# A hybrid transformer block: a new order of the first tiles and modulation sums, and the last token block's final down chunks in two column quarters

## The edit

Opening: the hi and lo splits of the first two weight chunks are cut in two pieces, by the feature tiles that are ready first and those that come later; the products of a feature tile are issued by kind (hi by hi, lo weight by hi, then hi weight by lo h), not tile by tile; VectorE makes the first two h_full tiles itself; the last modulation row of the scale half goes directly to TensorE; fewer constant matmuls stand between. End: for the last token block, chunks 10 and 11 are run over 256 output columns at a time, the right quarter into a bank of its own, which is gated, added and squared by itself.

```diff
                 pool.tensor_scalar(h_full[kt % 4][:], x_T[:, kt, :], amp1[:, kt:kt + 1], shift1[:, kt:kt + 1],
                                    ALU.mult, ALU.add).then_inc(h_full_made, 1)
 
-            for kt in FIRST_KTS[0]:
+            for kt in range(2, 5):
                 hidden_full(kt)
             for j, n in enumerate(("lam_q1", "lam_k1", "lam_q2", "lam_k2")):
                 pool.dma_start(lamv[:, j, :], a[n].to_broadcast([P, DH])).then_inc(small_in, 16)
...
                 pool.wait_ge(x2_sq, b + 1)
                 pool.tensor_tensor(ms_n[:, b:b + 1], ms_n[:, b:b + 1], ms_h[:, b:b + 1], ALU.add).then_inc(pool_seq, 1)
                 pool.wait_ge(pool_seq, 9 + b)
+                if b == NBLK - 1:
+                    pool.wait_ge(x2_sq, NBLK + 1)
+                    pool.tensor_tensor(ms_n[:, b:b + 1], ms_n[:, b:b + 1], ms_q, ALU.add).then_inc(pool_seq, 1)
+                    pool.wait_ge(pool_seq, 10 + b)
                 pool.tensor_tensor(rs_n[:, b:b + 1], ms_n[:, b:b + 1], half[:, 0:1], ALU.pow).then_inc(rstd2, 1)
...
 
             pe.wait_ge(cols_ready, 2)
 
-            def direct(q, k):
-
+            def direct(q, k, gs=(0, 1), last=False):
+
+                n = len(FIRST_KTS[q])
                 dst, w = (sum_ps, SUM_W) if q == 0 else (last_ps, P)
                 pe.wait_ge(ada1_in[q][k], 16)
-                for g in range(2):
-                    for m in range(len(FIRST_KTS[q])):
+                for g in gs:
+                    for m in range(n):
                         pe.matmul(dst[g][:, m, :], ada1[q][k][:, g, m * P:(m + 1) * P],
-                                  c_act[:, k:k + 1].to_broadcast([P, w]), start=k == 0 and m == 0, stop=False)
+                                  c_act[:, k:k + 1].to_broadcast([P, w]), start=k == 0 and m == 0,
+                                  stop=last and m == n - 1)
 
             def keep_busy(n):
...
                     mm = pe.transpose(xt_bank(kt)[:, r * P:(r + 1) * P], x_nat[:, r, kt * P:(kt + 1) * P], ident[:])
                 mm.then_inc(xt_made, 1)
 
-            def mod_part(q):
+            def add_up(q, g, last=True):
 
                 n = len(FIRST_KTS[q])
                 dst, w = (sum_ps, SUM_W) if q == 0 else (last_ps, P)
-                pe.wait_ge(ada1_added, [KT - 2, 2 * KT - 3][q])
-                for g in range(2):
-                    for m in range(n):
-                        mm = pe.matmul(dst[g][:, m, :], ada1_sum[q][:, g, m * P:(m + 1) * P], ones[:, 0:w],
-                                       start=False, stop=m == n - 1)
-                mm.then_inc(mod1_made, 1)
+                for m in range(n):
+                    mm = pe.matmul(dst[g][:, m, :], ada1_sum[q][:, g, m * P:(m + 1) * P], ones[:, 0:w],
+                                   start=False, stop=last and m == n - 1)
+                return mm
 
             def query_part(t, kts):
...
                 if KT - 1 in kts:
                     mm.then_inc(tile_made[t % 2], 1)
 
+            def hi_hi(kt):
+
+                pe.wait_ge(h_hi_made, kt + 1)
+                for t in range(2):
+                    pe.matmul(query_ps[t][:], w_hi[0][:, kt, t * P:(t + 1) * P], h_hi[:, kt, :], start=kt == 0, stop=False)
+
+            def hi_lo(kt):
+
+                for t in range(2):
+                    pe.matmul(query_ps[t][:], w_lo[0][:, kt, t * P:(t + 1) * P], h_hi[:, kt, :], start=False, stop=False)
+
+            def lo_hi(kt):
+
+                pe.wait_ge(h_ready, kt + 1)
+                for t in range(2):
+                    mm = pe.matmul(query_ps[t][:], w_hi[0][:, kt, t * P:(t + 1) * P], h_lo[:, kt, :],
+                                   start=False, stop=kt == KT - 1)
+                    if kt == KT - 1:
+                        mm.then_inc(tile_made[t], 1)
+
             for kt in range(KT):
                 turn_x(kt)
             pe.wait_ge(xt_read, 1)
-            keep_busy(4)
-            mod_part(0)
-            keep_busy(3)
-            chunk_ready(0)
+            keep_busy(2)
+            pe.wait_ge(ada1_added, KT - 3)
+            add_up(0, 1, last=False)
+            direct(0, KT - 1, gs=(1,), last=True)
+            pe.wait_ge(ada1_added, KT - 2)
+            add_up(0, 0).then_inc(mod1_made, 1)
+            keep_busy(2)
+            pe.wait_ge(first_hi, 1)
+            for kt in range(0, 3):
+                hi_hi(kt)
+            pe.wait_ge(first_lo, 1)
+            for kt in range(0, 3):
+                hi_lo(kt)
+            for kt in range(3, 5):
+                hi_hi(kt)
+                hi_lo(kt)
             for kt in FIRST_KTS[0]:
-                for t in range(2):
-                    query_part(t, (kt,))
+                lo_hi(kt)
             pe.wait_ge(xt_read, KT)
             direct(1, 0)
-            pe.wait_ge(first_split, 1)
+            pe.wait_ge(first_lo, 2)
             query_part(2, FIRST_KTS[0])
+            query_part(3, range(0, 4))
+            pe.wait_ge(ada1_added, 2 * KT - 3)
+            add_up(1, 0)
+            add_up(1, 1).then_inc(mod1_made, 1)
+            query_part(3, range(4, 5))
+            chunk_ready(0)
+            hi_hi(5)
+            hi_lo(5)
+            hi_hi(6)
+            hi_lo(6)
+            lo_hi(5)
+            hi_hi(7)
+            hi_lo(7)
+            lo_hi(6)
+            lo_hi(7)
             chunk_ready(1)
-            query_part(3, range(0, 4))
-            mod_part(1)
-            query_part(3, range(4, 5))
-            for kt in FIRST_KTS[1]:
-                for t in range(2):
-                    query_part(t, (kt,))
             for t in range(2, 4):
                 query_part(t, FIRST_KTS[1])
             s = chunk_ready(2)
...
             down(10, 0)
             down(10, 1)
             chunk_ready(CH_DN + 11)
-            for b in range(NBLK):
+            for b in range(NBLK - 1):
                 if b >= 2:
                     down(10, b)
                 down(11, b).then_inc(dn_made, 1)
+
+            def last_quarter(q, bank):
+
+                blk, w = slice((NBLK - 1) * P, NBLK * P), slice(q * QW, (q + 1) * QW)
+                for c in (10, 11):
+                    s = (CH_DN + c) % 2
+                    k0, k1 = DN_KTS[c]
+                    for k in range(k0, k1):
+                        wh, wl = t_hi[s][:, k - k0, w], t_lo[s][:, k - k0, w]
+                        start, stop = q == 1 and c == 10 and k == k0, c == 11 and k == k1 - 1
+                        pe.matmul(bank[:, 0:QW], f_hi[:, k, blk], wh, start=start, stop=False)
+                        pe.matmul(bank[:, 0:QW], f_hi[:, k, blk], wl, start=False, stop=False)
+                        mm = pe.matmul(bank[:, 0:QW], f_lo[:, k, blk], wh, start=False, stop=stop)
+                return mm
+
+            last_quarter(0, second_ps[NBLK - 1]).then_inc(dn_made, 1)
+            last_quarter(1, first_ps[0]).then_inc(dn_made, 1)
 
 
         @block.scalar
...
 
             for kt in range(KT):
                 copy_x(kt)
-            make_hi(0, None)
+            def hi_part(n, q, done):
+
+                act.wait_ge(w_loaded[n], 16)
+                k0, k1 = FIRST_KTS[q][0], FIRST_KTS[q][-1] + 1
+                act.activation(w_hi[n][:, k0:k1, :], w_raw[n][:, k0:k1, :], ACT.Copy).then_inc(done, 1)
+
+            hi_part(0, 0, first_hi)
             act.wait_ge(xt_read, KT)
             act.wait_ge(amp_ready, 1)
             for kt in FIRST_KTS[0]:
                 hidden_hi(kt)
-                if kt == 2:
-                    make_hi(1, None)
+            hi_part(1, 0, first_hi)
+            for n in range(2):
+                hi_part(n, 1, w_hi_made[n])
             act.wait_ge(amp_ready, 2)
             for kt in FIRST_KTS[1]:
                 hidden_hi(kt)
...
                     for b in range(NBLK):
                         square_half(b, 0, x2_half, None, half2_sq, sq2_junk)
             for b in range(NBLK):
-                square_half(b, 1, x2_made, half2_sq, x2_sq, sq2_junk)
+                if b < NBLK - 1:
+                    square_half(b, 1, x2_made, half2_sq, x2_sq, sq2_junk)
+                else:
+                    for q in range(2):
+                        act.wait_ge(x2_made, NBLK + q)
+                        act.wait_ge(x2_sq, NBLK - 2 + q)
+                        act.activation(sq2_junk[1 - q][:, 0:QW], x1[:, b, HW + q * QW:HW + (q + 1) * QW], ACT.Square,
+                                       scale=D ** -0.5, accum_out=ms_q if q else ms_n[:, b:b + 1]).then_inc(x2_sq, 1)
                 act.wait_ge(rstd2, b + 1)
                 act.wait_ge(x2_scaled, b + 1)
                 act.activation(o_nat[:, b, 0:HW], x1[:, b, 0:HW], ACT.Copy, scale=rs_n[:, b:b + 1]) \
...
 
                 for k in ks:
                     dve.wait_ge(ada1_in[q][k], 16)
-                    total = ada1_sum[q][:]
+                    gs = slice(0, 1 if (q, k) == (0, KT - 1) else 2)
+                    total = ada1_sum[q][:, gs, :]
                     if k == N_DIRECT[q]:
```

(54 more changed lines are left out.)

## What the kernel has to compute

```python
c_act = jax.nn.silu(c)
mod = (c_act @ w_ada + b_ada)[:, None, :]
sh1, sc1, gt1, sh2, sc2, gt2 = jnp.split(mod, 6, axis=-1)
h = rmsnorm(x, g_norm1) * (1 + sc1) + sh1            # x is 512 x 1024
(a_q, a_kv, i_q, i_k, i_w, b_q, ...) = split_cols(h @ w_in)
...                                                   # three attention branches, merged
x = x + gt1 * (merged @ w_out)
h2 = rmsnorm(x, g_norm2) * (1 + sc2) + sh2
f_g, f_u = jnp.split(h2 @ w_gate_up, 2, axis=-1)
x = x + gt2 * ((jax.nn.silu(f_g) * f_u) @ w_down)
return rmsnorm(x, g_final)
```

## Baseline

| | |
|---|---|
| median of 3 runs | 1010.43 us (1010.35 to 1011.69) |
| the profiled execution's own time | 1010.29 us, span 1008.5 us |
| TensorE matmuls | 988.0 us busy, 98% of the span |
| VectorE | 480.3 us, 48% |
| ScalarE | 380.4 us, 38% |
| GpSimd | 100.6 us, 10% |
| mean granted TensorE clock | 0.996 |
| chain that ended last | PE 93%, issue 2%, the rest 1% or less each |

### Its profile

One profiled execution on the slowest core, in us unless ns is written; L12 is line 12 of the kernel. 1 busy time (PEld: TensorE's weight loads), 2 busy tenths in 40 slices (PEclk: granted clock), 3 DMA queues, 4 the chain that ended last, 5 costly groups with the idle time before them and its releaser, 6 DMA issues.

```text
span 1008.5 us, 12639 instructions
## 1 busy us (share of the span) xinstructions
PE 988.0 (98%) x4897; PEld 803.9 (80%) x4897; DVE 480.3 (48%) x822; ACT 380.4 (38%) x675; POOL 100.6 (10%) x138
## 2 busy tenths in 40 slices
PE   7999999999999999999999999999999999999997
PEld 4678988878877777788888888988888888888885
DVE  4654778833235335663746464743443343331323
ACT  5254432255465666642232232442322322221222
POOL 1510000000054422200000002000000000000401
PEclk9999999999999999999999999999999999999998
DMA  8875225412230201165465652123344434232312
GB/s 327 267 232 165 84 84 146 123 45 68 80 107 22 70 25 32 33 208 188 156 198 181 220 194 84 63 84 104 104 127 151 138 104 146 84 105 84 125 43 83
DMA packets 88162, 123.11 MB, mean 122 GB/s; under 512 B 4824, under 2 KB 69941, under 8 KB 87986
## 3 DMA queue, kind: packets, MB, share of 16 engines
q1 hardware_dynamic: 87442, 115.98, 35.5%
q0 software_dynamic: 528, 6.22, 2.0%
q10 hardware_dynamic: 144, 0.26, 0.1%
HBM read 119.77 MB, written 8.45 MB: 127 GB/s over the span
## 4 chain that ended last, share of the span: by engine, by line
PE 93%; issue 2%; POOL 1%; ACT 1%; DMA 1%; DVE 1%; SPq 0%; POOLq 0%; DVEq 0%
PE tile_ps L839 19%; PE tile_ps L841 18%; PE tile_ps L840 18%; PE t_ps L1065 2%; PE s_ps L1047 2%; PE o_ps L1094 2%; PE o_ps L1246 1%; PE o_ps L1247 1%; PE tile_ps L1246 1%; PE s_ps L1246 1%; PE t_ps L1246 1%; PE o_ps L1248 1%; PE tile_ps L1247 1%; PE s_ps L1247 1%; PE t_ps L1247 1%
## 5 line engine op out<-in xcount | busy, mean ns | idle before, releaser
L839 PE MATMUL tile_ps<-h_hi,w_hi 128*128 128x512 f32 x736 | 292.6, 398 | 0.6 <-ACT z L1362 0.2
L841 PE MATMUL tile_ps<-h_hi,w_lo 128*128 128x512 f32 x736 | 287.1, 390 | 0.0
L840 PE MATMUL tile_ps<-h_lo,w_hi 128*128 128x512 f32 x736 | 286.8, 390 | 0.0
L1727 DVE TENSOR_TENSOR w_lo<-w_raw,w_hi 128x2048 fp32r<-128x2048 f32 (+3 forms) x61 | 133.4, 2187 | 163.6 <-ACT w_hi L1355 163.6
L839 PEld LDWEIGHTS tile_ps<-h_hi,w_hi 128*128 128x128 f32 x736 | 138.2, 188 | 36.9 <-issue 8.2
L841 PEld LDWEIGHTS tile_ps<-h_hi,w_lo 128*128 128x128 f32 x736 | 138.1, 188 | 29.4
L840 PEld LDWEIGHTS tile_ps<-h_lo,w_hi 128*128 128x128 f32 x736 | 138.3, 188 | 27.0 <-issue 0.2
L1355 ACT ACTIVATE w_hi<-w_raw 128x2048 fp32r<-128x2048 f32 (+3 forms) x62 | 111.1, 1792 | 48.2 <-DMA w_raw<-in_w_in_dram 11.1
L1724 DVE TENSOR_TENSOR t_lo<-t_raw,t_hi 128x2048 fp32r<-128x2048 f32 (+1 forms) x15 | 32.7, 2183 | 85.9 <-ACT t_hi L1353 85.8
L1493 ACT ACTIVATE nl<-nl,cst 128x256 f32<-128x256 f32 (+3 forms) x81 | 43.1, 532 | 49.3 <-DVE cst L1924 49.2
L1353 ACT ACTIVATE t_hi<-t_raw 128x2048 fp32r<-128x2048 f32 (+1 forms) x15 | 27.0, 1800 | 81.7 <-PE s_ps L1248 53.5
(11 more groups left out here) (385 smaller groups left out, 1670.7 us busy)
## 6 DMA issues: line engine op xcount, KB each, us to landing
w_raw<-in_w_in_dram SPq DMA_DIRECT2D x31, 1024.0 KB, 5.4
w_raw<-in_w_gate_up_dram SPq DMA_DIRECT2D x22, 1024.0 KB, 7.2
ada<-in_w_ada_dram SPq DMA_DIRECT2D x12, 1024.0 KB, 5.6
t_raw<-in_w_down_dram SPq DMA_DIRECT2D x10, 1024.0 KB, 5.1
row_copies<-row_flat POOLq DMA_DIRECT2D x1, 5632.0 KB, 21.4
ada<-in_w_ada_dram SPq DMA_DIRECT2D x8, 640.0 KB, 12.1
ada<-in_w_ada_dram SPq DMA_DIRECT2D x8, 512.0 KB, 4.5
ada<-in_w_ada_dram SPq DMA_DIRECT2D x8, 384.0 KB, 9.4
```

What stands on the lines that cost most here:

```text
L839: pe.matmul(dst[0:mw, :], wh, x_hi[:, kx, :], start=start, stop=False)
L840: pe.matmul(dst[0:mw, :], wh, x_lo[:, kx, :], start=False, stop=False)
L841: mm = pe.matmul(dst[0:mw, :], wl, x_hi[:, kx, :], start=False, stop=stop)
L1727: dve.tensor_tensor(w_lo[s][:, 0:kt, 0:n_cols], w_raw[s][:, 0:kt, 0:n_cols], w_hi[s][:, 0:kt, 0:n_cols].bitcast(F32), ALU.subtract) \
```

## Measured

Change in run time: -0.63%.

The changed kernel took 1005.25 us (median of 4 runs, 1004.47 to 1006.29) against 1011.06 us (4 runs, 1010.35 to 1013.46) for the kernel before: ratio 0.9937, 95% interval 0.9922 to 0.9952. So it is faster by 4 to 6 us, depending on which runs of the kernel before stand beside it; why that wanders is part of the answer.

The account below looks back on a forecast made before the run. The prediction took the kernel to be bound by TensorE, 98% busy. About 4.6 us from the opening and net 0.5 us from the end, together about 5 us, gave 1005.3 us, range 1003.0 to 1007.8.

Parts of the forecast that it names:

- an opening worth about 4.6 us: First two tiles: about 4 us from products starting and ending earlier, plus about 0.7 off TensorE's second wait.
- an end worth 0.5 us: Last block: 48 half-width matmuls cost some 0.2 us more; gate product, sum and square on 256 columns take 0.7 less.
- an end of the first 30 products near 38 us: Opening, first two tiles: the 30 matmuls, which ended at 42.17 us before, end near 38, 4 us gained.
- a second wait shorter by 0.7 us: Opening: TensorE's second wait of 1.49 us shrinks by about 0.7, since the first products wait for h_hi only.
- The way to the other side: Opening: VectorE's extra work or late transfers delay the second modulation sum, TensorE idles at lower clock; about 1013 us, slower 0.03.
- Everything between should only shift: Between opening and end: TensorE, 98% busy, does not wait, so time saved at the opening should reach the end.
- two terms that were both off: Last block: narrower matmuls cost some 0.2 us more; the work behind the last one takes 0.7 us less.
- the 4 us to be gained: Opening: the first 30 products start near 30.5 instead of 33.70 us and end near 38 instead of 42.17.

## Looking back

### Why the prediction came true, and where it did not

The prediction was 1005.3 us, from an opening worth about 4.6 us and an end worth 0.5 us. Measured were 1005.25 and, in a second series, 1005.92 us.

- **The main cause is the opening, where TensorE starts its first products earlier and waits less.** With the new opening and the old end the kernel took 1007.66 us, 0.9976 (0.9967 to 0.9985) of before; with the new end alone the ratio was 1.0007 (0.9994 to 1.0019). The prediction said that products of w_hi with h_hi need neither the lo split of the weights nor h_lo, so that TensorE starts at about 30.5 instead of 33.70 us. In the trace of the changed kernel it starts at 30.50, with no wait before it. With the order of the first 30 products alone undone, the first product waited 2.28 us for h_lo and started at 32.90, chunk 2 came 1.49 us later, and the kernel took 1008.48 us, 0.9990 of before, where the whole change gives 0.9956. So this order is the largest part that was tested by itself, but not all of the opening. In the profiles the lead of 4.49 us at chunk 2 (61.69 to 57.20) is made up of about 1.5 us from the order, 1.5 from the lower clock in the profile of before (8.47 us for 30 products, 6.93 in the kernel with the order undone, whose clock stayed up), 0.8 from an h_lo that is ready sooner (33.70 to 32.90) and 0.7 from a shorter second wait. Which of the smaller splits, VectorE's two h_full tiles, the row sent directly and the order in the second part brings the last two was not tested.
- **The opening's sizes came out in this pair of profiles.** Forecast were an end of the first 30 products near 38 us, a second wait shorter by 0.7 us and 4.6 us in sum. Measured: 37.88, 1.49 to 0.75 us (now ended by h_hi and no longer by h_lo, as forecast), and a lead of 4.49 us at chunk 2. The way to the other side that the prediction named was that VectorE, with two h_full tiles and six smaller splits, would finish the second modulation sums too late; the changed kernel has four such splits, and the sums were 0.21 us late.
- **"Everything between should only shift" failed.** The lead fell from 4.49 us at chunk 2 to 3.51 us at the last block (995.76 to 992.25). TensorE came to chunk 4 earlier than its weights: the 1 MB load took 21.24 us beside the 5.6 MB table copy, and its split ended a wait of 0.82 us that the kernel before does not have. With the copy held back the load landed in 5.0 us, the wait was gone from the trace, and the lead went only from 4.79 to 4.68 us. That kernel took 1006.21 us, 0.9961 of before, which can't be told from the 0.9956 of the changed kernel on another chip; but on its own chip it was 1.45 us faster than the new opening with the old end, of which the traces give the end 0.43. The Trainium skill, page "DMA: Bandwidth & Descriptors", section "Issuing engines are not separate DMA queues", says that transfers started by different engines run on the same 16 DMA engines and interleave. By that rule GpSimd's copy can slow SyncE's load, and these two landings agree.
- **The end came out as forecast, by two terms that were both off.** Forecast were 0.2 us more for narrower matmuls and 0.7 us less behind them, 0.5 net. The first is a slip: by the prediction's own figures, 48 matmuls at 0.12 us less 24 at 0.225 are 0.36 us. Measured: 0.42 more (5.63 us from first to last start, 5.21 before) and 0.86 less (3.49 us from the last matmul to the last store's issue, 4.35 before), 0.44 net. Of the 0.86, the gate product, the sum and the square give 0.75, as forecast; the other 0.11 lie between the last matmul's start and the gate product's (0.43 to 0.32 us), which the prediction left out. That the two errors nearly cancel is luck. In the kernel before with the new end alone the stretch took 9.11 us, where the kernel before takes 9.56, but the total, 1011.57 us at a ratio of 1.0007 (0.9994 to 1.0019), does not resolve it.
- **The lower clock was taken for a fixed part of the kernel before.** The prediction read 30 products in 8.47 us, 0.28 each, as the lower clock, and counted its cost into the 4 us to be gained up to the end of these products. The reading was right: with the wait of the kernel before filled by three more constant matmuls the clock stayed up and a product took 0.23 us, which makes 6.8 us for 30. But of 28 runs of the kernel before only 8 had a granted clock of 0.996 or 0.997 (1011.31 us), and 20 had 0.998 or 0.999 (1009.67 us); in another series it was 8 of 15. So 1.6 to 2.2 us of the measured difference exist in some runs of before and not in others. Against the runs that kept their clock the change brings 3.3 us (1009.24 to 1005.92). The filled kernel took 1010.28 us, near the 1010.11 of before: it never lost its clock, but its filler ended late, and it stands 0.6 us above the runs that had not lost it either.
- **Why the sum still met the time: in part by luck.** The opening lost 1.0 us of its lead on the way, which was not foreseen: the lead of the two profiles is 3.95 us at the last store, not 5.1, and some 1.5 us of that are the lower clock in the one profile of before. The runs lie further apart than the profiles, for two reasons outside the mechanism. The profiled run of the changed kernel was the slowest of its four (1006.29 us; the others 1004.47 to 1005.47). And that the first medians are 5.8 us apart fits a set of four runs of before that fell mostly to the lower clock, as the profiled one did (0.996); of the other three the clock is not known, so this is argued and not shown. Without the clock's part the profiles give some 2.4 us, runs of like clock 3.3; what makes up this difference is not shown. Nor is all of the step from 2.0 us, which the opening alone brought among runs of like clock on one chip, to these 3.3 on another: the end (0.44) and a wait at chunk 4 that was 1.30 us there and 0.80 here account for 0.9 of the 1.3.

The Trainium skill, page "TensorE: Matmul & The Clock Gate", section "What's actually happening", says that the number of matmuls at the lower clock differs from run to run of one kernel. The Trainium skill speaks there of a kernel's start; in this case the mean clock was lower in 8 of 28 runs of the kernel before, and the one profiled run of it fell behind a wait that ended at 33.70 us, within the opening.

What stays open: how much of the 0.9 us at chunk 4 can be had in the total time, and what decides in a given run whether the clock falls behind a wait of 2.0 to 2.4 us.

### What to carry to other kernels

When a product is split into hi and lo terms, issue first the terms whose operands are made first, and let the lo terms follow: here the terms of one sum could be issued in another order, and TensorE no longer waited for the last operand of the first group. An earlier start asks for every later transfer earlier too; look for a load whose landing had little slack and that shares the DMA engines with a bulk copy. And before a stretch at the lower clock in one profile is counted as a gain, look at the granted clock of all the runs.

### What was not expected of the hardware

- Behind a wait of 2.39 or 2.40 us TensorE fell to 1.2 GHz in two profiles, and in one of them a second time behind a wait of 1.98 us; behind one of 2.28 us in a third profile it did not, though 2 of that kernel's 11 runs had the lower mean clock. So the length of the wait alone does not decide. All 26 runs of the kernels with the new opening in full, which has no wait ahead of the first products, were at 0.998 or above.
- A matmul of 256 columns follows the one before by 0.12 us (47 steps in 5.63 us), although each still loads its own 128 by 128 weights; one of 512 columns takes 0.227 us (23 steps in 5.21 us), so halving the width costs 6% per column.
- The 1 MB load of chunk 4 landed in 5.0 us with the 5.6 MB copy held back, in 19.9 to 21.7 us when it was issued 3.8 to 4.9 us after that copy (six profiles), and in 17.9 us when it was issued 7.1 us after it (one profile).
